# Picking the first group's rows in two parts, one of them woven into expert 0's gate and up products

**Profile.** The page is one execution under the profiler, slowest core; times in us unless marked ns, Lnnn a source line. Parts: engine busy times, 40 slices in busy tenths (PEclk is TensorE's granted clock), DMA queues, the critical chain, the costliest instruction groups (busy, mean ns, idle before and its releaser), DMA issues.

```text
span 1946.6 us, 28605 instructions
## 1 busy us (share of the span) xinstructions
PE 1871.2 (96%) x11936; PEld 1352.2 (69%) x11936; DVE 705.6 (36%) x1773; ACT 584.6 (30%) x1212; POOL 245.3 (13%) x208
## 2 busy tenths in 40 slices
PE   6999999999999999999999999989999899999997
PEld 6887777777777767788986666556665565656663
DVE  5331223333766668701042232322323222222222
ACT  5323333333443444422312232212212122121322
POOL 2433343433000000144100000000000000000000
PEclk9999999999999999999999999999999999999999
DMA  9554233234232232145489999999999999999995
GB/s 284 134 147 118 66 86 82 70 71 92 45 76 44 55 117 79 44 142 195 191 349 420 429 426 426 427 427 427 427 426 427 427 428 426 428 427 427 427 423 231
DMA packets 177745, 505.95 MB, mean 260 GB/s; under 512 B 52930, under 2 KB 136258, under 8 KB 151754
## 3 DMA queue, kind: packets, MB, share of 16 engines
q1 hardware_dynamic: 175306, 495.66, 66.5%
q0 software_dynamic: 2304, 8.39, 1.1%
HBM read 495.88 MB, written 16.53 MB: 263 GB/s over the span
## 4 chain that ended last, share of the span: by engine, by line
PE 81%; DMA 16%; ACT 1%; DVE 1%; issue 0%; SPq 0%; POOL 0%; POOLq 0%; ACTq 0%; DVEq 0%
PE banks L967 26%; PE banks L1375 13%; PE banks L1124 9%; PE banks L1400 8%; DMA x_region<-in_w_up 7%; DMA at_region<-in_w_up 7%; PE banks L1297 6%; PE banks L1376 3%; PE banks L1104 3%; PE banks L1076 2%; PE banks L1054 2%; PE banks L1346 2%; DMA ht_region<-in_w_up 2%; PE banks L1016 1%; PE banks L1215 1%; PE banks L1061 1%
## 5 line engine op out<-in xcount | busy, mean ns | idle before, releaser
L967 PE MATMUL banks<-ht_rounded,ring_rounded 128*128 128x512 f32 x1056 | 359.2, 394 | 0.7 <-ACT at_region L1538 0.7
L967 PEld LDWEIGHTS banks<-ht_rounded,ring_rounded 128*128 128x128 f32 x1056 | 195.1, 188 | 53.3 <-issue 13.8
L1375 PE MATMUL banks<-at_region,ht_region 128*64 128x256 f32 x800 | 179.0, 382 | 9.3 <-DMA at_region<-in_w_up 9.3
L864 POOL TENSOR_TENSOR ring_rounded<-ring_region,at_rounded 128x512 fp32r<-128x512 f32 (+1 forms) x92 | 115.9, 1291 | 511.3 <-ACT at_rounded L1477 511.3
L1376 PE MATMUL banks<-at_region,ht_region 128*64 128x256 f32 x768 | 175.3, 388 | 0.0
L2269 DVE SCALAR_TENSOR_TENSOR at_rounded<-banks,small,ring_rounded 128x512 fp32r<-128x512 f32 x128 | 96.1, 751 | 208.8 <-ACT ring_rounded L1763 207.9
L1763 ACT ACTIVATE ring_rounded<-banks,small 128x512 fp32r<-128x512 f32 x128 | 88.0, 687 | 241.3 <-PE banks L1400 241.3
L2262 DVE COPY consts<-banks 128x128 f32<-128x128 f32 x64 | 18.7, 292 | 388.1 <-PE banks L1385 388.1
L1375 PEld LDWEIGHTS banks<-at_region,ht_region 128*64 128x64 f32 x800 | 109.1, 138 | 67.3 <-issue 21.1
L967 PE MATMUL banks<-ht_rounded,at_rounded 128*128 128x512 f32 x352 | 142.7, 405 | 1.0 <-ACT at_region L1530 0.7
L1753 ACT ACTIVATE ring_region<-banks,consts 64x256 f32<-64x256 f32 x64 | 30.0, 469 | 364.4 <-PE banks L1376 364.1
(11 more groups left out here) (300 smaller groups left out, 3488.2 us busy)
## 6 DMA issues: line engine op xcount, KB each, us to landing
at_region<-in_w_gate SPq DMA_DIRECT2D x23, 2048.0 KB, 30.0
at_region<-in_w_up SPq DMA_DIRECT2D x22, 2048.0 KB, 27.6
at_region<-in_w_down SPq DMA_DIRECT2D x22, 2048.0 KB, 23.9
ring_region<-in_w_in SPq DMA_DIRECT2D x36, 1024.0 KB, 5.9
x_region<-in_w_down SPq DMA_DIRECT2D x17, 2048.0 KB, 26.6
x_region<-in_w_up SPq DMA_DIRECT2D x15, 2048.0 KB, 28.9
x_region<-in_w_gate SPq DMA_DIRECT2D x14, 2048.0 KB, 29.9
ring_region<-in_w_gate SPq DMA_DIRECT2D x9, 2048.0 KB, 32.6
```

Source lines behind the costliest of these rows:

```text
L864: ins = nc.gpsimd.tensor_tensor(w_low[n % RING][:, ks, 0:width], ring[n % RING][:, ks, 0:width], w_high[n % 2][:, ks, 0:width].bitcast(F32 ...
L967: ins = mm(out, w[:, k, 0:width], h[:, k, :], start=k == 0 and i == 0, stop=k == KT - 1 and i == 2)
L1375: mm(place[0:CAP, 0:D_EXPERT], x, gate[j], start=j == 0, stop=j == KT - 1)
```

**Starting point.**

| what | value |
|---|---|
| time, median of 3 | 1949.46 us (1948.17 to 1949.99) |
| the profiled execution's own time | 1948.38 us |
| its span in the trace | 1946.6 us |
| mean granted TensorE clock | 0.991 |
| PE busy | 1871.2 us (96%) |
| DVE busy | 705.6 us (36%) |
| ACT busy | 584.6 us (30%) |
| HBM read | 495.88 MB |
| chain that ended last | PE 81%, DMA 16% |

**Task.**

```python
h = rms_norm(x, ln2[l])
x = x + hier_moe(h, router_group_w[l], ..., w_gate[l], w_up[l], w_down[l])
...
# inside hier_moe, for the tokens of each expert e
return (jax.nn.silu(xc @ w_gate[e]) * (xc @ w_up[e])) @ w_down[e]
...
y = jnp.zeros((N, D), h.dtype).at[slot_tok].add(ybuf * slot_w[:, None])
```

**Change tried.** The first half of group 0 (256 slot columns) is cut into two parts of 128 columns, experts 0 and 1 and experts 2 and 3. `pick` is built in three pieces instead of one. Four products of the first part run ahead; the other twelve stand one by one in front of the blocks of gate and up of expert 0, each four blocks ahead of the block that uses it. The eight small products that bring the rows' roots to the slots (`root_of_slots`) move from before expert 0's gate and up to behind it. The second part is picked between expert 0's gate and up and `place_marks`, with three PSUM places instead of four; on DVE its copies stand behind the computation of the marks. The filler products ahead of the ranks go from 16 to 11. The later groups are as before. The diff, cut to its core:

```diff
+FIRST_PARTS = ((0, 2 * CAP), (2 * CAP, HALF))
+FIRST_MORE = len(FIRST_PARTS) - 1
...
-        def half_places(g, h):
-            return (whole_banks if h or g else first_banks, TURN4)
+        first_places = ((banks[:, 6, :], banks[:, 2, :], banks[:, 3, :], banks[:, 0, :]), (banks[:, 2, :], banks[:, 3, :], banks[:, 0, :]))
...
-            keep_busy(16)
+            keep_busy(11)
...
+            def pick_first(part, j):
+                lo, hi = FIRST_PARTS[part]
+                if j == 0:
+                    pe.wait_ge(first_picks, part + 1)
+                if part == 0 and j == 0:
+                    pe.wait_ge(idx_ready, 1)
+                    pe.wait_ge(xg_in[0], 16)
+                places = first_places[part]
+                at = j - len(places)
+                if at >= 0:
+                    pe.wait_ge(xT_v if at % 2 else xT_a, part * KT // 2 + at // 2 + 1)
+                mm(places[j % len(places)][:, 0:hi - lo], first_rows[:, j, :], pick[:, lo:hi], start=True, stop=True).then_inc(picked, 1)
...
+                if begins_all(c, g) and any(e8 * CAP == lo for lo, _ in FIRST_PARTS[1:]):
+                    picks, done = -1, KT // 2
...
+                def root_of_slots():
                     for i in range(PER):
-                        mm(place[0:CAP, RSTD + i * N_GROUPS:RSTD + (i + 1) * N_GROUPS], pick[:, i * CAP:(i + 1) * CAP], row_rstd,
-                           start=True, stop=True)
+                        ins = mm(place[0:CAP, RSTD + i * N_GROUPS:RSTD + (i + 1) * N_GROUPS], pick[:, i * CAP:(i + 1) * CAP],
+                                 row_rstd, start=True, stop=True)
+                    return ins
+
+                if e8 == 0 and not begins_all(c, g):
+                    root_of_slots()
...
+                    if begins_all(c, g) and e8 == 0 and j + len(first_places[0]) < KT:
+                        pick_first(0, j + len(first_places[0]))
...
+                if e8 == 0 and begins_all(c, g):
+                    pe.wait_ge(pick_ready, 1)
+                    ins = root_of_slots()
...
+                        for part in range(1, len(FIRST_PARTS)):
+                            for j in range(KT):
+                                pick_first(part, j)
                         place_marks(c)
...
-            pick_half(0, 0)
+            for j in range(len(first_places[0])):
+                pick_first(0, j)
...
+            def copy_first(part):
+                lo, hi = FIRST_PARTS[part]
+                for j in range(0, KT, 2):
+                    act.wait_ge(picked, part * KT + j + 1)
+                    fn(xT[:, 0, j, lo:hi], first_places[part][j % len(first_places[part])][:, 0:hi - lo], ACT.Copy, scale=ln2_sb[:, j:j + 1]).then_inc(xT_a, 1)
...
-            build_pick(0, 0)
+            v.tensor_copy(group_slots, slot_of_row[:, 0:PER]).then_inc(own_slots, 1)
+            dve.wait_ge(own_slots, 1)
+            pick_by_slots = pick.rearrange("p (e s) -> p e s", e=PER)
+            for lo, hi in FIRST_PARTS:
+                es = slice(lo // CAP, hi // CAP)
+                v.tensor_tensor(pick_by_slots[:, es, :], bcast(iota, 1, es.stop - es.start),
+                                bcast(group_slots[:, es], 2, CAP), ALU.is_equal).then_inc(first_picks, 1)
+            es = slice(HALF // CAP, PER)
+            v.tensor_tensor(pick_by_slots[:, es, :], bcast(iota, 1, PER - es.start), bcast(group_slots[:, es], 2, CAP),
+                            ALU.is_equal).then_inc(pick_ready, 1)
...
+            copy_first(0)
             link(v.tensor_tensor(cand2, tops, bcast(ranks, 1, 2), ALU.mult))
...
+                        for part in range(1, len(FIRST_PARTS)):
+                            copy_first(part)
                         take_marks(c)
```

More of the change, by code:

```diff
@@ L553, in picks_ahead, with half_after @@
         def picks_ahead(c, g):
-            return g * 2 * KT if fast(c) else (c * N_GROUPS + g) * KT + N_GROUPS * KT
+            return g * 2 * KT + (FIRST_MORE * KT if g else 0) if fast(c) else (c * N_GROUPS + g) * KT + N_GROUPS * KT + FIRST_MORE * KT
         def copies_ahead(c, g):
-            return g * KT if fast(c) else (c * N_GROUPS + g) * (KT // 2) + N_GROUPS * KT // 2
+            return g * KT + (FIRST_MORE * KT // 2 if g else 0) if fast(c) else ((c * N_GROUPS + g) * (KT // 2) + N_GROUPS * KT // 2
+                                                                               + FIRST_MORE * KT // 2)
+        def half_after(g, h):
+            return h * (KT // 2) + (FIRST_MORE * KT // 2 if h and not g else 0)
         def begins_all(c, g):
@@ L616, in hybrid_block_moe_kernel @@
         g_copied, xg_in, out_landed = sem("g_copied"), [sem(f"xg_in{b}") for b in range(2)], sem("out_landed")
+        first_picks = sem("first_picks")
         rstd_copied, own_slots, pick_ready, picked = (sem("rstd_copied"), sem("own_slots"),
@@ L1277, in _ @@
             keep_busy(6)
+            first_rows = xg[0].rearrange("r (p k) -> r k p", k=KT)
+            def pick_first(part, j):
[10 more added lines that the diff above has]
+                mm(places[j % len(places)][:, 0:hi - lo], first_rows[:, j, :], pick[:, lo:hi], start=True, stop=True).then_inc(picked, 1)
             def pick_half(g, h):
                 pe.wait_ge(pick_ready, g + 1)
-                pe.wait_ge(idx_ready, 1)
-                pe.wait_ge(xg_in[g % 2], g // 2 * 16 + 16)
-                place, turn = half_places(g, h)
                 rows = xg[g % 2].rearrange("r (p k) -> r k p", k=KT)
+                if not h:
+                    pe.wait_ge(xg_in[g % 2], g // 2 * 16 + 16)
                 for j in range(KT):
-                    if (h or g) and j == TURN4.index(0):
+                    if j == TURN4.index(0):
                         pe.wait_ge(hid_done, g * PER + PER // 2 * h)
-                    if (h or g) and j == TURN4.index(2):
+                    if j == TURN4.index(2):
                         pe.wait_ge(y_v, 2 * (g * PER + PER // 2 * h - 1) - 1)
-                    if (h or g) and j == TURN4.index(3):
+                    if j == TURN4.index(3):
                         pe.wait_ge(y_v, 2 * (g * PER + PER // 2 * h - 1))
-                    i = last_user(turn, j)
+                    i = last_user(TURN4, j)
                     if i is not None:
-                        pe.wait_ge(xT_v if i % 2 else xT_a, copies_ahead(0, g) + h * 8 + i // 2 + 1)
+                        pe.wait_ge(xT_v if i % 2 else xT_a, copies_ahead(0, g) + half_after(g, h) + i // 2 + 1)
                     slots = pick[:, h * HALF:(h + 1) * HALF]
-                    mm(place[turn[j]][:, 0:HALF], rows[:, j, :], slots, start=True, stop=True).then_inc(picked, 1)
+                    mm(whole_banks[TURN4[j]][:, 0:HALF], rows[:, j, :], slots, start=True, stop=True).then_inc(picked, 1)
             def pick_rows(c, g, i, b, first):
@@ L1356, in gate_up @@
                 picks = e8 // (PER // 2) if fast(c) and e8 % (PER // 2) == 0 else None
-                done = copies_ahead(c, g) + (picks or 0) * (KT // 2)
+                done = copies_ahead(c, g)
+                if picks:
+                    done += half_after(g, picks)
+                if begins_all(c, g) and any(e8 * CAP == lo for lo, _ in FIRST_PARTS[1:]):
+                    picks, done = -1, KT // 2
                 if e8 == 0 and not fast(c):
@@ L1360, in gate_up @@
                     pe.wait_ge(xT_v, done + 8)
-                if picks is not None:
+                if picks is not None and (g or e8 >= PER // 2):
                     i = max(j for j in range(KT) if TURN4[j] == 1)
@@ L1364, in gate_up @@
                 fence(c, g)
-                if e8 == 0:
+                def root_of_slots():
                     for i in range(PER):
-                        mm(place[0:CAP, RSTD + i * N_GROUPS:RSTD + (i + 1) * N_GROUPS], pick[:, i * CAP:(i + 1) * CAP], row_rstd,
-                           start=True, stop=True)
+                        ins = mm(place[0:CAP, RSTD + i * N_GROUPS:RSTD + (i + 1) * N_GROUPS], pick[:, i * CAP:(i + 1) * CAP],
[3 more added lines that the diff above has]
+                    root_of_slots()
                 for j in range(KT):
@@ L1729, in copy_half @@
             def copy_half(g, h):
-                place, turn = half_places(g, h)
                 for j in range(0, KT, 2):
-                    act.wait_ge(picked, picks_ahead(0, g) + h * KT + j + 1)
-                    fn(xT[:, 0, j, :], place[turn[j]][:, 0:HALF], ACT.Copy, scale=ln2_sb[:, j:j + 1]).then_inc(xT_a, 1)
+                    act.wait_ge(picked, picks_ahead(0, g) + 2 * half_after(g, h) + j + 1)
+                    fn(xT[:, 0, j, :], whole_banks[TURN4[j]][:, 0:HALF], ACT.Copy, scale=ln2_sb[:, j:j + 1]).then_inc(xT_a, 1)
+            def copy_first(part):
[3 more added lines that the diff above has]
+                    fn(xT[:, 0, j, lo:hi], first_places[part][j % len(first_places[part])][:, 0:hi - lo], ACT.Copy, scale=ln2_sb[:, j:j + 1]).then_inc(xT_a, 1)
             def square_rows(c, g, b):
```

(16 more changed lines are left out.)

**Effect.** Slower: a run takes 0.6% more time than it did.

The change makes the kernel slower. The kernel after takes 1961.19 us in the median (six runs, 1960.19 to 1961.95), against 1949.72 us for the kernel before in the same comparison (six runs, 1947.28 to 1952.44). The ratio is 1.006 with a 95% interval of 1.0048 to 1.0071, that is 9.4 to 13.8 us. The forecast was 1949.8 us.

The account below looks back on a forecast made before the run. Behind the start of the experts, the weight transfers' rate was taken to bound the kernel. PE 2.4 us later, 1.9 given back, +0.5 us: forecast 1949.8 us, range 1946.2 to 1952.6 us.

Parts of the forecast that it names:

- 2.4 us lost by PE: From expert 1 on, PE is 2.4 us later: `place_marks` at about 1004.4 us, where it stood at 1001.99 before.
- A pick of half the columns was taken to cost half: In group 0's first half, the first part takes half of 7.40 us and the second would need 3.7 us.
- A woven block was taken to cost the sum of its parts: In expert 0, gate and up stay unchanged beside the first part's picks; expert 0 and its roots end near 996.9 us.
- DVE's marks hold the second part: Second part's copies stand behind marks ending at 999.7 us; twelve picks through three banks then take some 4.3 us.
- PE starts 1.4 us earlier for five fillers less: Ahead of the picks, five filler products fewer let PE start about 1.4 us earlier.
- The weave closes the gap of the transfers: Between 996 and 1004 us, starting expert 0's gate and up some 8 us earlier closes nearly all of 2.9 us idle.
- PE's time at expert 4 decides: The load issued at 1053.67 us waits for PE; PE's time there decides how much of the gain is kept.
- 1.9 us are given back there: At expert 4's load, landing takes 8.3 us, an estimated 6.4 its own; empty transfers there save some 1.9 us.

**Why the prediction was wrong.**

The prediction said: no change, 1949.8 us, 2.4 us lost by PE and 1.9 us given back. Measured were 1961.19 us against 1949.72 us, 11.5 us more. The main cause is the cost on PE of the picks, the products that bring the gathered rows of the first group to their slots. It has two shares, and the forecast had neither: 6.7 us for cutting each pick into two of half the columns, and 4.1 us for weaving the first of them between gate and up, which are products of another shape.

**A pick of half the columns was taken to cost half.** The forecast took half of the 7.40 us of the old sixteen picks for each of the two parts. This is the step that failed first. A pick of 128 columns takes 0.44 us, nearly the 0.46 us of one of 256: with nothing woven, the first part's sixteen took 6.99 us and the second's 7.18 us. Cutting the old picks in two in the kernel before, and nothing else, took the sixteen from 7.40 to 14.09 us and the kernel from 1948.33 to 1954.99 us. It is the first share: 6.7 us. The trace before already held the sign: over the picks PE was busy for 7.5 us and the weight loads for 7.2 us. Half as many streamed columns leave the loads as they are. That the loads hold the pace is read from this and from two runs with the same 64 passes of 128 columns: with weight loads of 128 columns (312 ns in the median) they took 14.09 us, with loads of 64 columns (207 ns), two products side by side, 4.13 us. The Trainium skill states in "TensorE: Matmul & The Clock Gate", section "LDWEIGHTS (loading the stationary operand)", that a load's time goes by its own columns. The trace agrees in so far as the load stayed at 311 ns when the streamed columns were halved. By the formula in the same section of the Trainium skill ("TensorE: Matmul & The Clock Gate") a load of 128 columns would take 128 / 1.2 = 107 ns, as an estimate; the measured length is far above it, and the measurement decides.

**A woven block was taken to cost the sum of its parts.** The forecast left gate and up as they were and put half of an old pick beside them: 0.23 and 0.43 us, 0.66 us. Measured: 1.21 us. Of this 0.44 us is the narrow pick, 0.43 us gate and up, and the rest, just under 0.35 us, comes from going between products of 128x128 and of 128x64 and back. With picks of 256 columns the same blocks took 1.33 us with whole picks and 0.86 us with picks cut into two products of 64 output columns, 0.47 us less, though the picks by themselves cost nearly the same (sixteen whole ones 0.46 us each, a cut one 0.43 us). Twelve blocks at that 0.35 us make 4.1 us, the second share. A second reading bears it out: from the first pick to the products of the marks the changed kernel needs 26.9 us, and 22.1 us with the same picks not woven; of these 4.8 us, 0.8 are the wait told next, which leaves 4.0. The Trainium skill says in "TensorEngine Tiling (Array Packing)", section "Key Properties": "Changing tiling mode (not just tile) drains the TensorE". The trace agrees: the loss goes when the shape is kept, with the same waits and signals. With every pick of the first half made as two products of 64 output columns, and the rest of the change as it is, the kernel took 1951.97 us. The Trainium skill also says there, in "TensorEngine Tiling (Array Packing)", section "Key Properties": "Different tiles can execute LdWeights and Matmul in parallel". The trace agrees there too: the pick cut into two half-width products took 0.22 us instead of 0.44 us.

**DVE's marks hold the second part.** The marks are DVE's work that `place_marks` needs, and the forecast let the second part of the picks wait for them. That is true in kind, but small: PE waited 0.8 us. The marks ended at 1007.4 us and not at 999.7, as DVE's last copy of the first part came at 1001.8 us, at the end of the slow weave. The last twelve picks behind them took 5.49 us, where the forecast had 4.3. The clock was lower behind the wait, 0.73 in the window from 1005 to 1010 us. The forecast's own sum is also slightly off: 999.7 and 4.3 make 1004.0 and not 1004.4, and +0.5 on 1949.5 us makes 1950.0 and not 1949.8. Neither changes the outcome.

**PE starts 1.4 us earlier for five fillers less.** Fillers are products that only keep PE busy. Counted from one event ahead of the change in each trace, DVE's 128x512 product of `row_hot` (the common event below), the picks begin 1.3 us earlier, but for another reason. In the trace of before the clock stood at 0.64 and 0.80 of full speed over the fillers, and they ended late; in the kernel with the old sixteen fillers and narrow picks, at full clock, PE reached the picks just as early as the changed kernel did (9.41 and 9.40 us behind that event). At full clock both wait for DVE's choice of the experts, and fewer fillers bring nothing. They do bring something when the clock dips: it did so in three of the eight traces, and in the two of them with eleven fillers (0.79 and 0.64, 0.80 and 0.63 in the same windows) the picks began 9.60 us behind the event, 0.2 us late instead of 1.3. So the whole loss against a kernel before at full clock is the sum 6.7 + 4.1 + 0.8 = 11.6 us. The traces show 10.2 us at the products of the marks, and 11.5 with the 1.3 us of the clock; the times show 11.5 us. Whether the other executions of the kernel before ran at full clock there is not shown: only one was profiled, and its own time, 1948.38 us, is that of the rest (medians of 1948.33 to 1949.72 us).

**The weave closes the gap of the transfers.** Nearly right where it was looked for (DMA share 0.64 before, 0.87 after, from 996 to 1004 us), and worth nothing: the gap came back at 1010 to 1020 us (0.04 and 0.39), since expert 1 began 11.3 us later.

**PE's time at expert 4 decides.** Right, and the most useful step: the loss is there in full when the load that waits for expert 4's gate and up is issued, and it is not made up later. The delay of the issues of SP, the queue that loads the weights, against the kernel before stood at 10.4 us from expert 1 to about 260 us behind the common event, without a change of more than 0.1 us. In the six other kernels it was as constant, at 0.5 to 5.8 us. The transfers show why it stays. These are the windows of the 160 us behind the common event, in the kernel before and in the changed one (us, busy times of PE, weight loads, DVE, ACT and GpSimd, granted clock, DMA share, GB/s):

```profile
975.89:1135.89 160.00, 159.05 (x1190) 111.79 (x1191) 51.26 (x136) 36.59 (x69) 2.61 (x4) 0.99 0.97 401
```

```profile
976.84:1136.84 160.00, 157.02 (x1128) 105.29 (x1129) 49.94 (x138) 31.61 (x64) 2.62 (x4) 0.99 0.92 375
```

At 375 instead of 401 GB/s, 4.2 MB less were moved. In the next 140 us the transfers run at 426 and 427 GB/s with a DMA share of 1.01 in both, so that no room is left to catch up, and 4.2 MB at that rate are 9.7 us. The same working gives 5.2 us for the old kernel with narrow picks (its delay is 5.4) and 0.4 us for the one with nothing woven and half-width picks (0.5).

Later than about 280 us behind the common event the delay is no longer constant: it goes in steps between 8.8 and 12.8 us in the changed kernel, and between -1.7 and 4.2 us in the one with nothing woven and half-width picks. What makes these steps was not tried. With the 1.3 us of the clock added, five of the seven early delays lie within 0.5 us of what the median rose by, and the other two within 1.4 us.

**1.9 us are given back there.** Wrong. The load landed 8.1 us after its issue instead of 8.3, although the transfers had already begun to run dry: their share in the 0.7 us ahead of the issue was 0.44, and 0.99 in the kernel before. The forecast had taken 6.4 us as the load's own time, 1.5 us of it to start. No run shows that term: in the eight traces this load landed 7.8 to 9.2 us after its issue. From its issue to the last store's piece of the chain there are 888.8 us before and 889.4 us after.

What stays open: two kernels miss the match of delay and median, the one that is as changed but with all picks of the first half in the shape of gate and up (4.5 us by the traces, 3.3 by the times) and the one that weaves nothing and has that shape too (1.8 and 3.2). In their profiled executions another 2.0 and 2.4 us came between expert 4's load and the last store (890.8 and 891.2 us instead of 888.8). The runs of both are spread over some 4.5 us, and no run isolates it. And why the picks' weight load takes 307 ns, where that of the filler products took 192 ns in the mean, was not tried. The picks take their weights from every sixteenth element of a row; that this is the reason is a guess.

**What to carry to other kernels.**

Before a product is cut into narrower ones, look at the row of its weight loads: if they are busy for nearly the whole time of the passes, half the streamed columns cost the full time, and two parts cost twice. Before two kinds of product are woven, look whether they use the array in the same shape; if not, put one of them into the shape of the other, and the weave costs no more than the sum of its parts (here 0.86 us a block, 0.43 and 0.43). And work brought forward in front of a queue pays only if the releases behind it come forward too; judge a change by the bytes moved up to the point where the transfers run at full rate, not by the gap that it closes.

**What the runs showed of the hardware that was not expected.**

- A float32 product with 128x128 weights from the gathered rows took two passes, of 0.22 us each for 128 streamed columns (64 in 14.09 us) and 0.23 us for 256 (32 in 7.40 us); the filler products of the same shape (128x128 weights, 128 columns) took 0.12 us a pass (1.39 us for 12).
- Two products of 64 output columns into the two halves of a bank took 0.22 us at 128 columns and 0.43 us at 256, where the single product of 128 output columns took 0.44 and 0.46 us.
- Going from 128x128 products to 128x64 products and back cost 0.35 us with picks of 128 columns and 0.47 us with picks of 256.
- Three of four waits of PE in this stretch had a lower granted clock behind them. After a wait of 2.2 us (one part, half-width picks) the clock was 0.77 from 1005 to 1010 us, and 32 products that take 1.75 us took 2.88 us. Between the two levels, 1.2 and 2.4 GHz, that is a mix of both. After a wait of 2.1 us in the kernel with one part and whole picks it stayed at 1.00, and they took 1.97 us. With no wait (nothing woven, half-width picks) it was 1.00 and they took 1.75 us.
- A low clock also came without a longer wait: from 977 to 980 us it was 0.64 in the trace of before and 1.00 in that of the kernel with narrow picks, with the same instructions and the same single wait of 0.5 us in front.
